# Neighbourhood scores of heads 1 to 7 on all 128 rows, query tiles padded with zeros and filled by DMA, and GpSimd's arrival at one barrier ahead of its weight loads

## The diff under test

The barrier is split into two halves, `arrive` (drain and add 1) and `meet` (wait for all five). GpSimd arrives at the barrier behind the prep of the neighbourhood group first; then it waits for the last prep matmul, issues the two z loads, sets two areas of 64 rows by 2048 columns to zero, and only then meets the others. In prep the loads are gone.

Two tiles `c.Qz`, 128 rows by 2048 columns each, lie in the unused columns of `c.Wbuf`. Tile 1 serves the odd heads: rows 0 to 63 are zero, rows 64 to 127 take the queries of the head by a transfer from `N.qkT`. Tile 0 serves heads 2, 4 and 6 the other way round. The score matmuls of heads 1 to 7 then read all 128 rows of the key plane (both heads' keys) and the padded query tile; the zero rows remove the other head's part. Head 0 stays as it was. SP issues the transfer of a head's queries just ahead of its table load, 256 KB each, 14 in all.

```diff
+    c.Qz = [c.Wbuf[:, 2048 * i:2048 * (i + 1)] for i in range(2)]
...
+def arrive(c, e):
+    e.drain().then_inc(c.bar, 1)
+
+def meet(c, e, n):
+    e.wait_ge(c.bar, 5 * n)
+
 def barrier(c, e, n):
-    e.drain().then_inc(c.bar, 1)
-    e.wait_ge(c.bar, 5 * n)
+    arrive(c, e)
+    meet(c, e, n)
...
-        if not rope and tt == NT - 1:
-            e.wait_ge(c.q_mm, 3 * (T + 1))
-            load_z(c, e, u // 2, 0)
-            load_z(c, e, u // 2, 1)
...
+    if hh >= 1 and i == 0:
+        e.wait_ge(c.n_zero, 2 * (l + 1))
+        e.wait_ge(c.n_q[hh % 2], 16 * q_loads(l, hh))
     for bi, kb in enumerate(NA_PLAN[i][1]):
         o = (n % 2) * 1024 + bi * 128
-        t = e.matmul(c.psall[:, o:o + 128], N.qkT[pr, 4 + hh // 2, kb * 128:(kb + 1) * 128], N.qkT[pr, hh // 2, i * 128:(i + 1) * 128])
+        kcol, qcol = slice(kb * 128, (kb + 1) * 128), slice(i * 128, (i + 1) * 128)
+        if hh == 0:
+            t = e.matmul(c.psall[:, o:o + 128], N.qkT[pr, 4, kcol], N.qkT[pr, 0, qcol])
+        else:
+            t = e.matmul(c.psall[:, o:o + 128], N.qkT[:, 4 + hh // 2, kcol], c.Qz[hh % 2][:, qcol])
     t.then_inc(c.n_S, 1)
...
+def q_sp(c, e, hh):
+    pr = slice((hh % 2) * 64, (hh % 2 + 1) * 64)
+    e.dma_start(out=c.Qz[hh % 2][pr, :], in_=c.N.qkT[pr, hh // 2, :]).then_inc(c.n_q[hh % 2], 16)
...
 def na_sp(c, e, l):
     N = c.N
+    q_sp(c, e, 1)
     e.dma_start(out=N.tab[1], in_=c.na_tab[l, 1, :, :]).then_inc(c.n_tab[1], 16)
     for n in range(NNI + 11):
         if n < NNI and n % NT == 0 and 1 <= n // NT < 7:
             hh = n // NT + 1
             e.wait_ge(c.n_P, l * NNI + n)
+            q_sp(c, e, hh)
             e.dma_start(out=N.tab[hh % 2], in_=c.na_tab[l, hh, :, :]).then_inc(c.n_tab[hh % 2], 16)
...
         prep_pool(c, e, c.N, 2 * l + 1, False)
         n += 1
-        barrier(c, e, n)
+        arrive(c, e)
+        e.wait_ge(c.q_mm, 3 * (2 * l + 2) * NT)
+        load_z(c, e, l, 0)
+        load_z(c, e, l, 1)
+        for i in range(2):
+            if i == 1:
+                e.wait_ge(c.n_zero, 2 * l + 1)
+            e.memset(c.Qz[i][(1 - i) * 64:(2 - i) * 64, :], 0.0).then_inc(c.n_zero, 1)
+        meet(c, e, n)
         for j in range(4):
             cv_load(c, e, l, j)
```

More of the change, by code:

```diff
@@ L356, in signals @@
     c.n_tab = [sem("n_tab%d" % i) for i in range(2)]
+    c.n_q = [sem("n_q%d" % i) for i in range(2)]
+    c.n_zero = sem("n_zero")
     c.n_st = [sem("n_st%d" % i) for i in range(2)]
@@ L856, in na_S, with q_loads @@
         e.wait_ge(c.n_T, l * NNI + n - 1)
+    if hh >= 1 and i == 0:
+        e.wait_ge(c.n_zero, 2 * (l + 1))
+        e.wait_ge(c.n_q[hh % 2], 16 * q_loads(l, hh))
     for bi, kb in enumerate(NA_PLAN[i][1]):
         o = (n % 2) * 1024 + bi * 128
-        t = e.matmul(c.psall[:, o:o + 128], N.qkT[pr, 4 + hh // 2, kb * 128:(kb + 1) * 128], N.qkT[pr, hh // 2, i * 128:(i + 1) * 128])
-    t.then_inc(c.n_S, 1)
+        kcol, qcol = slice(kb * 128, (kb + 1) * 128), slice(i * 128, (i + 1) * 128)
[3 more added lines that the diff above has]
+            t = e.matmul(c.psall[:, o:o + 128], N.qkT[:, 4 + hh // 2, kcol], c.Qz[hh % 2][:, qcol])
+    t.then_inc(c.n_S, 1)
+def q_loads(l, hh):
+    return (4 if hh % 2 else 3) * l + (hh + 1) // 2
+def q_sp(c, e, hh):
+    pr = slice((hh % 2) * 64, (hh % 2 + 1) * 64)
+    e.dma_start(out=c.Qz[hh % 2][pr, :], in_=c.N.qkT[pr, hh // 2, :]).then_inc(c.n_q[hh % 2], 16)
 NZ = 2 * NT
```

## The program it belongs to

```
qg = to_grid(_rmsnorm(q.reshape(b, L, h, d), qk_norm_w[0]) * (d ** -0.5))
kg = to_grid(_rmsnorm(k.reshape(b, L, h, d), qk_norm_w[1]))
vg = to_grid(v)
kb, vb = kg[:, :, row_idx], vg[:, :, row_idx]                  # 8 grid rows around each query row
s = jnp.einsum('bhrqd,bhrjkd->bhrqjk', qg, kb)                 # contraction over d = 64
s = jnp.where(col_ok[:, None, :], s + bias[None], -jnp.inf)    # 16 columns around each query
p = softmax(s)
o = jnp.einsum('bhrqjk,bhrjkd->bhrqd', p, vb)
o = o.reshape(b, L, NA_WIDTH) * jax.nn.silu(g)
```

## Where the time went without the edit

| | |
|---|---|
| median of 3 runs | 2363.5 us |
| the three runs | 2359.77, 2363.5, 2511.99 us |
| time of the profiled execution | 2362.88 us |
| its span (slowest core, core 7) | 2361.3 us |
| spans of all cores | 2343.1 to 2361.3 us |
| TensorE, ScalarE, VectorE, GpSimd busy | 86%, 64%, 58%, 38% of the span |

### Its profile

The page is one execution under the profiler, slowest core; times in us unless marked ns, Lnnn a source line. Parts: engine busy times, 40 slices in busy tenths (PEclk is TensorE's granted clock), DMA queues, the critical chain, the costliest instruction groups (busy, mean ns, idle before and its releaser), DMA issues.

```text
span 2361.3 us, 50810 instructions; the slowest of 8 cores (2343.1 to 2361.3 us)
## 1 busy us (share of the span) xinstructions
PE 2019.4 (86%) x16308; PEld 1113.5 (47%) x16308; DVE 1364.3 (58%) x2090; ACT 1500.9 (64%) x2266; POOL 907.9 (38%) x911
## 2 busy tenths in 40 slices
PE   2797999799699998588848979997996999985998
PEld 1344666455355465234423446664554554652443
DVE  3464444446488256688824645444465881666885
ACT  5246999656487556567622469996555874665663
POOL 3474001145211164378714731111552112553774
PEclk9998999899699999689978989998997999996999
DMA  9105000010643666476652040001006436755784
GB/s 228 31 1 67 16 11 11 18 21 5 112 136 122 117 146 166 141 231 230 197 103 37 1 75 11 8 11 37 1 8 126 141 115 126 168 135 160 253 261 147
DMA packets 198469, 232.06 MB, mean 98 GB/s; under 512 B 42812, under 2 KB 152380, under 8 KB 196168
## 3 DMA queue, kind: packets, MB, share of 16 engines
q1 hardware_dynamic: 147688, 196.17, 26.6%
q0 software_dynamic: 50528, 32.64, 10.7%
HBM read 185.65 MB, written 75.76 MB: 111 GB/s over the span
## 4 chain that ended last, share of the span: by engine, by line
PE 64%; DVE 10%; issue 9%; ACT 7%; DMA 4%; POOL 2%; POOLq 2%; SPq 1%; DVEq 0%; ACTq 0%
PE psall L511 17%; PE psall L710 11%; PE psall L697 6%; PE psall L1360 6%; PE psall L1738 5%; PE psall L880 3%; PE psall L1386 3%; PE psall L859 3%; DVE arena L1857 2%; ACT arena L970 2%; POOLq L388 2%; PE psall L1405 2%; DMA arena<-w_in 2%; PE psall L1379 1%; ACT psall L1926 1%
## 5 line engine op out<-in xcount | busy, mean ns | idle before, releaser
L511 PE MATMUL psall<-arena 128*128 128x512 bf16 x2048 | 464.1, 386 | 53.0 <-DMA arena<-w_in 32.1
L743 ACT ACTIVATE arena<-psall 128x1024 bf16<-128x1024 f32 x512 | 476.3, 1053 | 16.2 <-PE psall L697 15.6
L710 PE MATMUL psall<-arena 128*128 128x129 bf16 x4096 | 333.6, 223 | 10.0 <-DVE arena L770 5.2
L511 PEld LDWEIGHTS psall<-arena 128*128 128x128 bf16 x2048 | 199.3, 99 | 293.9 <-issue 72.8
L710 PEld LDWEIGHTS psall<-arena 128*128 128x128 bf16 x4096 | 236.3, 98 | 136.9 <-issue 132.3
L1738 PE MATMUL psall<-arena 128*128 128x512 bf16 x1024 | 244.6, 384 | 25.2 <-DVE arena L1825 22.3
L998 DVE TENSOR_TENSOR arena<-arena 128x640 bf16<-128x640 f32 (+1 forms) x256 | 195.2, 796 | 67.1 <-ACT arena L970 63.0
L697 PE MATMUL psall<-arena 64*128 64x512 bf16 x1024 | 202.2, 388 | 6.7 <-ACT arena L743 3.7
L538 ACT ACTIVATE arena<-psall 128x1024 f32<-128x1024 f32 x64 | 65.5, 1023 | 211.1 <-PE psall L511 211.0
L1324 POOL TENSOR_TENSOR arena<-arena 128x512 bf16<-128x512 f32 x128 | 132.1, 1061 | 172.3 <-ACT arena L1477 133.5
L970 ACT ACTIVATE arena<-psall 128x640 f32<-128x640 f32 (+1 forms) x256 | 167.3, 684 | 46.7 <-PE psall L859 35.8
(11 more groups left out here) (192 smaller groups left out, 3520.3 us busy)
## 6 DMA issues: line engine op xcount, KB each, us to landing
arena<-x SPq DMA_DIRECT2D x48, 512.0 KB, 6.7
arena<-na_tab SPq DMA_DIRECT2D x16, 1344.0 KB, 6.8
arena<-w_in POOLq DMA_DIRECT2D x20, 1024.0 KB, 23.9
sz_d<-arena SPq DMA_DIRECT2D x64, 256.0 KB, 2.4
xs_d<-arena SPq DMA_DIRECT2D x64, 256.0 KB, 3.4
arena<-xs_d SPq DMA_DIRECT2D x32, 512.0 KB, 4.2
arena<-s_d SPq DMA_DIRECT2D x64, 256.0 KB, 4.5
arena<-sz_d SPq DMA_DIRECT2D x32, 512.0 KB, 5.9
```

The costliest lines, as they stand in the source:

```text
L511: t = e.matmul(out, c.hdnT[:, k, tt * 128:(tt + 1) * 128], c.W8[:, k, j * 512:(j + 1) * 512], start=(k == 0), stop=(k == 7))
L710: t = e.matmul(c.bank(4 + bk)[:, off:off + 129], D.Pt[i % 3][:, a * 128:(a + 1) * 128], D.V[:, kt, h, :], start=(kt == 0 and off == 0), st ...
L743: e.activation(out=D.Pt[i % 3], in_=c.psall[:, (i % 2) * 1024:(i % 2 + 1) * 1024], func=AF.Exp).then_inc(c.a_P, 1)
```

## Measured

The kernel now needs 1.4% less time.

The changed kernel took 2327.06 us (median of 4 runs, 2323.72 to 2331.26) against 2361.64 us for the kernel before beside it on the same chip. The ratio is 0.9859, 95% interval 0.9834 to 0.9884: 1.4% faster, a saving of some 34 us where 42 were forecast. Taken again in another session the ratio was 0.986 [0.9842, 0.9879]. In some executions the cores of one half of the chip, or of both, run at a lower clock for long stretches, as in the one of 2511.99 us of the kernel before: the ratios leave these slow executions out, and in the two profiles that have such stretches (all heads on 128 rows without copies, and the table in two parts, whose execution still counts in its ratio) they lie outside the neighbourhood attention.

What follows compares the result with a forecast made beforehand. TensorE was taken to bound the warm loop by little, with long barrier stops for GpSimd's drain. 2362.9 - 22.0 (barrier) - 21.0 (padding) + 1.0 (collision) gave 2320.9, so 2321 us, range 2303 to 2344 us.

Steps and rivals of the forecast that it cites:

- rival C: Head 0: table and z loads collide at the full bound, 4 us in each layer, 2328 us; chance 0.08.
- The barrier: Barrier ahead of attention: TensorE starts 0.18 us behind ScalarE's last copy, gaining 11.5 and 10.5 us, together 22.0 us.
- The zero fills: GpSimd behind its barrier arrival: two fills of 1.9 us, together 3.8 us, cost nothing on the path.
- The query transfers cost nothing: SP's queue: 14 copies of 256 KB cost nothing; the table behind comes up to 2.4 us later, of some 10 available.
- The padded scores: Score matmuls of heads 1 to 7: 128 rows remove 0.2 us per step, 22.4 us of TensorE's time per layer.
- VectorE becomes the bound: Warm loop: VectorE's 32.35 us becomes the floor, 35.4 us per 32 steps, saving 10.5 us per layer, 21 us together.
- Rival A: Warm loop: runs down to VectorE's floor, 42.4 us saved there, 2299.5 us in all; chance 0.12.
- rival B: Heads 1 to 7: the padding brings nothing, 2341.9 us; chance 0.15 including the case that GpSimd still holds the barrier.
- The collision in head 0: Head 0: head 1's table flies beside the z loads; 0.5 us charged per layer, 1 us together, bounds 0 and 4.
- The slow clock counted as equally long: Head 0: phase at clock 0.50 equally long from the first score, no gain or cost; 3.6 us per layer possible either way.
- Rival D: Warm loop: less busy TensorE loses its clock, 0.48 us more per slow step, 2449 us if all 224; chance 0.03.
- The sum: Whole kernel: 2362.9 - 22.0 - 21.0 + 1.0 = 2320.9, so 2321 us, 1.8% faster than the median.

Runs made afterwards that it cites:

- the table in two parts: Changed kernel with each table loaded in two pieces, the first third and the rest, each with its own semaphore; ratio 0.9874.
- the kernel with the barrier alone: Kernel before with GpSimd arriving at the barrier ahead of the z loads, scores left on 64 rows, no query copies or zero fills; ratio 0.9949.
- after: Profile of the changed kernel, both parts of the change against the kernel before; its profiled execution took 2328.08 us.
- the one with the table first: Changed kernel with SP issuing a head's table ahead of the copy of its queries instead of behind it; ratio 0.9858.

## Afterwards

### Why the prediction was right or wrong

The time, 2327 us against 2321, lies in the range, with the two parts of the gain where the forecast had them. The time alone would say little: it also stands 1 us from rival C's 2328, whose mechanism did not occur. Three of its steps were wrong (the copies for nothing, VectorE as the bound, the slow clock unchanged) and two were mis-sized (the barrier, the collision).

**The barrier: right in mechanism, 3 us too large.** ScalarE is the last to arrive and TensorE follows after 0.19 us, as 0.18 us was taken from the earlier trace rows. On core 7 the layer-1 term came out too (the projections end 148.8 - 138.3 = 10.5 us earlier). But it was read on the slowest core, and that core had the longest stop in layer 1: over the cores this stretch took 145.3 to 148.8 us before and 137.4 to 138.5 after. The mean gain is 10.5 + 8.4 = 18.9 us instead of 22.0. The core read from was not the slowest one afterwards, so its term was not the one that counted.

**The zero fills: right.** 3.72 us for two against 3.8 forecast, hidden as said.

**The query transfers cost nothing: wrong.** Nobody waits for them, but the tables do. Without them the attention stage is 0.8 and 2.0 us shorter (1.8 and 1.2 behind head 0) and the waits for a table fall by 2.4 and 0.8 us (the kernel on 128 rows without copies). The step charged the table behind a copy with up to 2.4 us "of the some 10 us it has"; it has less. A table load may take as long as from its issue to step 9 of the head, and that time shrank with the loop: 9.3 us of flight for head 2's table on core 0, where the faster loop leaves 7.6 to 8.8 and the slower one left 9.4 to 9.9.

**The padded scores: right in place, a little small.** 0.28 us from the first score to z, 0.16 instead of 0.14 us from V to the score, head 0 unchanged, a step of 1.11 us. By the timeline 0.10 + 0.09 = 0.19 us per step are gone, by the busy time (35.08 - 30.12) / 32 = 0.16, where 0.2 was forecast. Cause and cure are shown by the kernel that has 128 rows without zeros. The Trainium skill, TensorEngine Tiling (Array Packing), section Key Properties, says that a change of the tiling mode drains TensorE, while a change of the tile alone does not. The trace agrees: 0.10 and 0.09 us too much at the two changes of a step before, and neither of them after.

**VectorE becomes the bound: wrong, and its number came out by luck.** The forecast took the floor of the fullest engine, 32.35 us, times the idle share of the engine that bound before, and got 35.4 us; 35.6 were measured. But with 6.8 us of VectorE's work gone the loop stayed at 35.5, and with as much of ScalarE's gone it went to 34.0. The busy share named the wrong engine: VectorE is filled to 92% by work that TensorE's scores do not wait for, while ScalarE, at 87%, is what TensorE's next scores wait for. Rival A, the loop at VectorE's floor, failed for the same reason, and rival B (the padding brings nothing) by the 9 us per layer that it brought alone.

**The collision in head 0: in its place, and too small.** The table of head 1 lands 11.8 us behind its issue, and ScalarE waits for it, 1.78 us on core 0, instead of the 0.5 charged per layer. What the step left out is that the tables of later heads come late too (head 1 on core 0 waited 1.38 us for the next one): 4.1 us of waits per core over both layers stand against the 1.0 charged. Rival C with its 4 us per layer had the z weights late; they were in time, as the first z matmul still comes 618.74 - 610.99 = 7.75 us behind the first score. The Trainium skill, DMA: Bandwidth & Descriptors, section Queues, rings and completion order, has each transfer engine take turns between queues by packet, from which the forecast had the table some 4 us later than alone and about 1 us late; the trace agrees: 5.0 us later (11.8 against 6.8) and 0.8 to 2.5 us late in layer 0.

**The slow clock counted as equally long: wrong.** It is the step that the kernel with the barrier alone tells of: 21.2 us behind the first score instead of 16.2, 4.0 us given back out of 19.3. In the changed kernel it is less, 18.3 and 17.9 us in its two profiles. The forecast had both signs as possible and 3.6 us per layer as their size, and took zero. The core that it was read from had the long form of the phase in layer 0 already (26.0 us, where the seven others had 12.8 to 16.9), and so did not show that it was the exception. Rival D, a slow clock all through the warm loop, did not occur: the clock is 1.00 in the warm stretches above. But its sign, a clock below 1.00 between heads 1 and 7, was seen once in after, on core 2 in head 3 (ACT, PE and a stretch of that core):

```profile
678.74 0.95 ACT L980 ACTIVATE arena<-arena 128x896 f32<-128x896 f32 x1 [2.25 <-DMA arena<-na_tab]
680.91 0.44 PE L873 MATMUL psall<-arena 128*128 128x128 bf16 x5 [2.74 <-ACT arena L993]
682.00:685.40 3.40, 3.40 (x27) 2.29 (x28) 2.66 (x4) 2.71 (x4) 0.00 (x0) 0.52 0.21 77
```

ScalarE waited 2.25 us for a table, TensorE stood still for 2.74 us behind it, and the clock fell to 0.50 for 3.4 us. That head took 20.9 us instead of 17.7, the largest loss in any warm head of after. The changed kernel taken again has three such falls and the one with the table first four, each behind a table wait of over 1.5 us; with no table late there is none between heads 1 and 7. So a late table can cost more than the wait, which the forecast had as a rival of its own and not as a consequence of its transfers.

**The sum.** 42.0 forecast; 35.1 in the mean of the cores. 3.1 of the difference are the barrier's size. The attention stage gave 15.3 where 20.0 stood in the sum (21.0 less 1.0): the heads behind head 0 are 17.2 us shorter and head 0 is 1.9 us longer (1.2 + 0.7) by clock and table, which leaves 15.3. The 17.2 are the 19.6 us of 14 warm heads at 1.4 us each, less some 2.4 us, most of it the tables of heads 2 and later, with the fall of the clock on core 2. The rest of the program is 0.9 us shorter, which is within what repeats.

### What to carry to other kernels

When a stop is removed, ask what ran its course in it: here the slow clock and a set of transfers, and both moved into the work behind. Read a term of the sum on all cores before multiplying it, and find the bound of a loop by taking work off one engine at a time, since the fullest engine need not be in the cycle. Where TensorE works with few rows in a phase of its own, look at that phase: here the head that the change left alone held nearly 12 us (21.0 + 20.8 against 15.0 + 15.1).

### What the runs showed of the hardware

**Whether head 0 runs on 64 or 128 rows bears on TensorE's clock.** With head 0 on 64 rows the granted clock stayed at 0.50 for 10.9 to 26.8 us behind the first score on every core of every kernel here; on core 0 of after TensorE was busy 9.51 and 10.00 of the first two 10 us. With head 0 on 128 rows, half of them zeros, it rose after 5.2 to 6.9 us on all eight cores in both layers of two kernels, with TensorE busy no more (9.00 of 10). The Trainium skill, TensorE: Matmul & The Clock Gate, Part 1, says that the gate is set by how busy the engine has been. Where the measurement differs, it decides: the stretch with more busy time kept the slow clock, and what set the two kernels without copies apart (5.5 to 7.0 us against 13.1 to 23.8) was the edit to head 0's rows alone. Whether it is the rows or the changes of the row number that go with them, and why, was not tried.

**A drain waits for the transfers that its engine has issued,** the memory fill behind them does not: GpSimd's drain stood 18.25 us until its two loads had landed, while two fills of 1.9 us run beside the same loads in after.

**A small copy in a queue with large loads costs itself more than them.** With the 256 KB copies ahead of them the load's median is 7.8 us instead of 7.3, and 8.5 with the copies behind (means of the eight cores' medians); the copy takes 3.1 to 4.4 us when it is issued ahead of the load and 8.6 to 9.5 when behind it.
